# A decoder layer's mixer: the mLSTM norm taken ahead of the last modulation slabs, and idle memory lent to seven weight loads

## What was changed

It has four parts.

- Memory: six units (`EARLY_UNITS`) are loaded into three slots at 154 to 166 KiB, as soon as the input is normalised; the four-KiB piece at 104.25 takes one value unit after the first three slabs. The two stages S5 and MASK then join at units 32 and 46, not 27 and 45. What lay at 154 to 166 KiB (gate biases, `wq`, `wglu`) is loaded later, after the eighth gate unit. `pf` and `msq` change places.
- VectorE: fewer slabs ahead of the mLSTM's division and norm, and three row maxima of the fox attention inside the norm; the last six slabs come behind the norm.
- TensorE: the mLSTM numerators move from behind step 14 to ahead of the fox scores of step 13, and its transposes from step 15 to step 14.
- GpSimd takes the output gate's half between pair loads 5 and 6 in place of behind the last; ScalarE's exponentials no longer wait for the last slab, since `pf` is off its buffer.

```diff
--- before.py
+++ after.py
@@ -138,12 +138,17 @@
                [82.0, 86.0, 160.0],
                [116.25, 120.25],
                [42.0, 46.0, 146.0],
-               [124.25 + 4 * i for i in range(5)] + [104.25]]
-STAGE_JOIN = [0, 27, 45, 60, 65, 69, 80]
-RING_STAGE, S5_STAGE, MASK_STAGE, KEY_STAGE, SCORE_STAGE, SLAB_STAGE, LAST_STAGE = range(len(STAGE_SLOTS))
+               [124.25 + 4 * i for i in range(5)] + [104.25],
+               [154.0, 158.0, 162.0], [104.25]]
+STAGE_JOIN = [0, 32, 46, 60, 65, 69, 80]
+(RING_STAGE, S5_STAGE, MASK_STAGE, KEY_STAGE, SCORE_STAGE, SLAB_STAGE, LAST_STAGE,
+ EARLY_STAGE, LENT_STAGE) = range(len(STAGE_SLOTS))
 SLOT_KIB = [_kib for _stage in STAGE_SLOTS for _kib in _stage]
 STAGE_FIRST = [sum(len(_stage) for _stage in STAGE_SLOTS[:_n]) for _n in range(len(STAGE_SLOTS))]
 SLOT, ROUND, BEFORE, STAGE = {}, {}, {}, {}
+
+EARLY_UNITS = {("f", 0): 0, ("g", 0): 1, ("g", 1): 2, ("fk", 2): 0, ("g", 6): 1, ("g", 7): 2}
+LENT_UNIT = ("mv", 2)
 
 
 def _assign_slots():
@@ -156,9 +161,14 @@
                 new = [STAGE_FIRST[stage] + i for i in range(len(STAGE_SLOTS[stage]))]
                 queue = new + queue
                 stage_of.update({slot: stage for slot in new})
-        slot = min(queue, key=lambda i: DONE[user[i]] if i in user else 0)
-        queue.remove(slot)
-        queue.append(slot)
+        if u in EARLY_UNITS or u == LENT_UNIT:
+            stage = LENT_STAGE if u == LENT_UNIT else EARLY_STAGE
+            slot = STAGE_FIRST[stage] + EARLY_UNITS.get(u, 0)
+            stage_of[slot] = stage
+        else:
+            slot = min(queue, key=lambda i: DONE[user[i]] if i in user else 0)
+            queue.remove(slot)
+            queue.append(slot)
         rounds[slot] = rounds.get(slot, 0) + 1
         SLOT[u], ROUND[u], BEFORE[u], STAGE[u] = slot, rounds[slot], user.get(slot), stage_of[slot]
         user[slot] = u
@@ -190,6 +200,8 @@
 SLAB_SEM = _free[:NFIRST_SLABS]
 LOADS_BEFORE = {STAGE_FIRST[S5_STAGE] + _k: 1 for _k in range(KB)}
 LOADS_BEFORE.update({_sem: 1 for _sem in SLAB_SEM})
+LOADS_BEFORE.update({STAGE_FIRST[SLAB_STAGE] + _n: 2 for _n in range(3)})
+LOADS_BEFORE[STAGE_FIRST[LAST_STAGE]] = 1
 
 
 def bcast(ap, n):
@@ -294,7 +306,7 @@
         pm = at("pm", [P, MH, NT, TOK], F32, 126.25)
         tx = at("state_products_x", [P, 2, 4, CH, OCH], F32, 130.25)
         ty = at("state_products_y", [P, 2, 4, CH, OCH], F32, 132.25)
-        pf = at("pf", [P, NPAIR, L], F32, 130.25)
+        pf = at("pf", [P, NPAIR, L], F32, 126.25)
         pt = at("pt", [P, 2, L], F32, 136.25)
         ctmp = at("ctmp", [P, 2, L], F32, 126.25)
         pb = at("pb", [P, 2, TOK], F32, 142.25)
@@ -318,7 +330,7 @@
         hall = at("hall", [TOK, MW], F32, 173.5)
         qr = at("qr", [MD, MH, TOK], F32, 175)
         qblk = at("qblk", [P, NPAIR, P], F32, 176)
-        msq = at("msq", [TOK, MW], F32, 126.25)
+        msq = at("msq", [TOK, MW], F32, 132.25)
         xown = at("xown", [P, KB, TOK], F32, 177.5)
 
         mt = at("mt", [P, 3, HALF], F32, 16)
@@ -360,7 +372,8 @@
         s_mixw = sem("mixer_weights_loaded")
         s_mfb = sem("output_gate_query_bias_loaded")
         s_x = [sem(f"x_loaded{i}") for i in range(XPIECES)]
-        loaded = [sem(f"slot_loaded{i}") for i in range(len(SLOT_KIB))]
+        loaded = [sem(f"slot_loaded{i}") for i in range(STAGE_FIRST[EARLY_STAGE])]
+        loaded += [loaded[STAGE_FIRST[SLAB_STAGE] + n] for n in range(3)] + [loaded[STAGE_FIRST[LAST_STAGE]]]
         s_pair = [sem(f"slab_pair_loaded{i}") for i in range(len(PAIR_KIB))]
         s_mod0 = loaded[STAGE_FIRST[S5_STAGE]:]
         w_mm = sem("unit_multiplied")
@@ -536,6 +549,10 @@
             def load(u):
                 if BEFORE[u] is not None:
                     sy.wait_ge(w_mm, DONE[BEFORE[u]])
+                elif STAGE[u] == EARLY_STAGE:
+                    sy.wait_ge(s_xn, KB)
+                elif STAGE[u] == LENT_STAGE:
+                    sy.wait_ge(s_slabd, 3)
                 elif STAGE[u] == S5_STAGE:
                     sy.wait_ge(s_ymm, 1)
                 elif STAGE[u] == MASK_STAGE:
@@ -663,15 +680,17 @@
                     load_pair(0)
             G.tensor_scalar(c_(PK), c_(PK), 1.0, None, ALU.mult).then_inc(s_apow, 1)
 
-            for r in range(1, len(PAIR_SLOT)):
+            for r in range(1, 6):
+                load_pair(r)
+            pool.wait_ge(s_mo, 1)
+            G.tensor_scalar(mofq[0:TOK, :], mofq[0:TOK, :], 0.5, 0.5, ALU.mult, ALU.add).then_inc(s_mos, 1)
+            for r in range(6, len(PAIR_SLOT)):
                 load_pair(r)
 
             def gate(b):
                 pool.wait_ge(s_gt, b + 1)
                 G.tensor_scalar(gates[:, b], gates[:, b], 0.5, 0.5, ALU.mult, ALU.add).then_inc(s_gs, 1)
 
-            pool.wait_ge(s_mo, 1)
-            G.tensor_scalar(mofq[0:TOK, :], mofq[0:TOK, :], 0.5, 0.5, ALU.mult, ALU.add).then_inc(s_mos, 1)
             gate(0)
             gate(1)
             gate(2)
@@ -819,13 +838,8 @@
             link(A(lf[:], lf[:], ACT.Exp, scale=-1.0))
             A(lf[:], lf[:], ACT.Ln, bias=1.0).then_inc(s_ln, 1)
             evac(6)
-            act.dma_start(wq[:], t_in["wq"]).then_inc(s_mixw, 16)
-            act.dma_start(wglu[:], t_in["wglu"]).then_inc(s_mixw, 16)
             act.dma_start(bv[:], t_in["bv"]).then_inc(s_mixw, 16)
             act.dma_start(ng[:], t_in["ng"]).then_inc(s_mixw, 16)
-
-            act.wait_ge(s_xn, KB)
-            act.dma_start(gates[:], t_in["gate_bias"]).then_inc(s_gbias, 16)
             conv_tanh(0)
             evac(7)
 
@@ -841,6 +855,11 @@
             A(y5[:], ydu[:], ACT.Gelu_apprx_tanh).then_inc(s_y5l, 1)
             conv_tanh(1)
             evac(8)
+            act.wait_ge(s_mixw, 32)
+            act.wait_ge(w_mm, DONE[("g", 7)])
+            act.dma_start(wq[:], t_in["wq"]).then_inc(s_mixw, 16)
+            act.dma_start(gates[:], t_in["gate_bias"]).then_inc(s_gbias, 16)
+            act.dma_start(wglu[:], t_in["wglu"]).then_inc(s_mixw, 16)
 
             A(mofq[0:TOK, :], mofq[0:TOK, :], ACT.Tanh, scale=0.5).then_inc(s_mo, 1)
             conv_tanh(2)
@@ -860,11 +879,11 @@
             gate_tanh(1)
             act.wait_ge(s_mvar, 1)
             A(mrms[:], mrms[:], ACT.Sqrt, bias=epst[0:TOK, 0:1], scale=1.0 / MD).then_inc(s_mstd, 1)
-            act.wait_ge(s_slabd, NSLAB)
             for i in range(NPAIR):
                 act.wait_ge(s_fm, i + 1)
                 A(pf[:, i], ps[FOX_BANK[i]][:], ACT.Exp, bias=nmx[:, i:i + 1], accum_out=rsum[:, i:i + 1]
                   ).then_inc(s_fe, 1)
+            act.wait_ge(s_slabd, NSLAB)
             fox_copy(0)
             fox_copy(1)
             gate_tanh(2)
@@ -1208,7 +1227,7 @@
                 n = s - NFULL
                 dve.wait_ge(s_vmm, n + 1)
                 if kind == "mv":
-                    dve.wait_ge(s_mixw, 64)
+                    dve.wait_ge(s_mixw, 32)
                     V.tensor_tensor(vm[:, t, :, 0:MD], ps[step_bank(s)][:, 0:MW].rearrange("p (h n) -> p h n", n=MD),
                                     bv[:, 0].rearrange("p (h n) -> p h n", n=MD), ALU.add).then_inc(s_vev, 1)
                 else:
@@ -1290,7 +1309,7 @@
                                 pm[:, 2 * q:2 * q + 2].rearrange("p h j t -> p (h j t)"), ps[4 + q][:],
                                 ALU.mult).then_inc(s_mp, 1)
             value_out(12)
-            slabs(22, 26)
+            slabs(22, 24)
             gate_bias(1)
 
             dve.wait_ge(s_glut, 1)
@@ -1302,9 +1321,8 @@
                 ins = V.tensor_scalar(ys[:, i].rearrange("p (c j) -> p j c", j=CH),
                                       pb[:, i].rearrange("p (j c) -> p j c", j=CH), 0.5, None, ALU.mult)
             ins.then_inc(s_ys, 1)
-            slabs(26, 28)
+            slabs(24, 26)
             value_out(13)
-            slabs(28, NSLAB)
 
             dve.wait_ge(s_mnum, 1)
             num = ps[6][0:TOK, 0:MH * (MD + 1)].rearrange("p (h n) -> p h n", n=MD + 1)
@@ -1317,7 +1335,21 @@
             link(V.tensor_tensor(msq[:], hall[:], hall[:], ALU.mult))
 
             V.tensor_reduce(mrms[:], msq[:].rearrange("p (h n) -> p h n", n=MD), AX.X, ALU.add).then_inc(s_mvar, 1)
-            value_out(14)
+
+            def fox_max(i):
+                dve.wait_ge(s_fs, i + 1)
+                b = ps[FOX_BANK[i]]
+                link(V.tensor_tensor(b[:, L - P:L], b[:, L - P:L], foxmask, ALU.add))
+                V.tensor_reduce(nmx[:, i:i + 1], b[:], AX.X, ALU.max, negate=True).then_inc(s_fm, 1)
+
+            def fox_normal(i):
+                dve.wait_ge(s_fe, i + 1)
+                link(V.reciprocal(rinv[:, i:i + 1], rsum[:, i:i + 1]))
+                V.tensor_scalar(pf[:, i], pf[:, i], rinv[:, i:i + 1], None, ALU.mult).then_inc(s_fn, 1)
+
+            fox_max(0)
+            fox_max(1)
+            fox_max(2)
             dve.wait_ge(s_mstd, 1)
             link(V.reciprocal(mrms[:], mrms[:]))
```

(31 more changed lines are left out.)

## The program it belongs to

```python
mod = silu(c) @ mod_w + mod_b            # 1024 -> 6*1024: shifts, scales, gates
h = rmsnorm(x, norm1_g) * (1 + sc1) + sh1
z = h @ w_in + b_in                      # S5 u, mLSTM qk/v/o/i/f, fox q/k/v/f, 3 x 1024 gates
y_s5 = s5(u) @ w_up_s5                   # state space, GELU, GLU
y_m  = (sigmoid(o) * headnorm(mlstm(q, k, v, i, f)) * norm_g) @ w_up_mlstm   # 4 heads of 96
y_f  = softmax(q k^T + F_t - F_s, causal) v @ w_up_fox                       # 6 heads of 64
x = x + g1 * ((g_s5 * y_s5 + g_m * y_m + g_f * y_f) @ w_out)
h = rmsnorm(x, norm2_g) * (1 + sc2) + sh2
x = x + g2 * ((silu(h @ w1) * (h @ w3)) @ w2)    # hidden 2816
return rmsnorm(x, final_g)
```

## Baseline

| | us |
|---|---|
| timed runs | 329.0 and 344.61, median 336.8 |
| the profiled execution: its time | 329.0 |
| its span, slowest core (cores: 320.9 to 327.5) | 327.5 |
| TensorE matmul busy | 286.2 (87%) |
| VectorE busy | 163.1 (50%) |
| ScalarE busy | 74.6 (23%) |
| GpSimd busy | 43.2 (13%) |
| transfers | 97.78 MB, mean 299 GB/s |
| the chain that ended last, by engine | TensorE 50%, DMA 23%, SyncE's queue 10%, VectorE 7%, issue 5% |

### One profiled run, no edit

One profiled execution on the slowest core, in us unless ns is written; L12 is line 12 of the kernel. 1 busy time (PEld: TensorE's weight loads), 2 busy tenths in 40 slices (PEclk: granted clock), 3 DMA queues, 4 the chain that ended last, 5 costly groups with the idle time before them and its releaser, 6 DMA issues.

```text
span 327.5 us, 4384 instructions; the slowest of 8 cores (320.9 to 327.5 us)
## 1 busy us (share of the span) xinstructions
PE 286.2 (87%) x1346; PEld 140.0 (43%) x1346; DVE 163.1 (50%) x368; ACT 74.6 (23%) x145; POOL 43.2 (13%) x86
## 2 busy tenths in 40 slices
PE   8999985999799999999999990499899999997673
PEld 2343331455533434556653640345553433453332
DVE  4459987899999588925344326702342000000004
ACT  0663443343414340003000001504020210320001
POOL 1530000857100000000000200001022000000000
PEclk9999999799979999997999997599999999999997
DMA  6999999999977999999999999979999999999940
GB/s 154 312 339 334 334 315 316 332 339 305 320 223 206 287 310 319 302 333 320 328 314 338 320 332 328 324 265 265 305 327 320 343 322 325 338 327 315 315 162 32
DMA packets 28319, 97.78 MB, mean 299 GB/s; under 512 B 3285, under 2 KB 4383, under 8 KB 27274
## 3 DMA queue, kind: packets, MB, share of 16 engines
q1 hardware_dynamic: 22610, 81.21, 76.8%
q0 software_dynamic: 3520, 12.85, 11.9%
q10 hardware_dynamic: 2168, 3.46, 4.0%
HBM read 96.72 MB, written 0.26 MB: 296 GB/s over the span
## 4 chain that ended last, share of the span: by engine, by line
PE 50%; DMA 23%; SPq 10%; DVE 7%; issue 5%; ACT 2%; DVEq 0%; ACTq 0%; POOLq 0%
PE bank L1501 20%; PE bank L1490 12%; DMA mod<-in_mod_first 10%; PE bank L1473 9%; DMA slab_pair<-in_mod_late 8%; SPq L553 7%; DMA slot_rows<-in_w 5%; SPq L561 2%; PE bank L1641 2%; DVE slab_pair L1079 2%; PE bank L1575 1%; PE bank L1565 1%; ACT hkr L775 1%; PE bank L1684 1%; PE bank L1429 1%
## 5 line engine op out<-in xcount | busy, mean ns | idle before, releaser
L1501 PE MATMUL bank<-slot_rows,h 128*64 128x512 f32 x224 | 53.0, 606 | 3.6 <-ACT hkr L775 2.3
L1473 PE MATMUL bank<-slot_values,h 128*128 128x384 f32 x128 | 45.7, 513 | 0.0
L1079 DVE SCALAR_TENSOR_TENSOR slab_pair<-slab_pair,cfb 128x1024 f32<-128x1024 f32 x24 | 28.3, 1219 | 26.5 <-DMA slab_pair<-in_mod_late 26.5
L1490 PE MATMUL bank<-h,slot 128*128 128x512 f32 x80 | 38.1, 631 | 3.1 <-DVE uj L1155 3.1
L1473 PEld LDWEIGHTS bank<-slot_values,h 128*128 128x128 f32 x128 | 25.1, 201 | 17.7 <-issue 3.8
L1501 PEld LDWEIGHTS bank<-slot_rows,h 128*64 128x64 f32 x224 | 16.7, 136 | 34.7 <-issue 34.7
L1501 PE MATMUL bank<-slot_rows,a 128*64 128x256 f32 x176 | 23.6, 387 | 7.1 <-DMA slot_rows<-in_w 6.8
L1490 PEld LDWEIGHTS bank<-h,slot 128*128 128x128 f32 x80 | 15.8, 203 | 24.5 <-issue 24.4
L1448 PE MATMUL bank<-h,slot 128*128 128x512 f32 x48 | 22.5, 605 | 3.0 <-ACT h L728 2.7
L654 POOL DMA_DIRECT2D slab_pair<-in_mod_late x12 | 8.7, 724 | 97.1 <-DVE slab_pair L1079 90.7
L1079 DVE SCALAR_TENSOR_TENSOR mod<-mod,cfb 128x1024 f32<-128x1024 f32 x16 | 18.9, 1221 | 4.3 <-DMA mod<-in_mod_first 4.2
(11 more groups left out here) (283 smaller groups left out, 349.2 us busy)
## 6 DMA issues: line engine op xcount, KB each, us to landing
slot_rows<-in_w SPq DMA_DIRECT2D x54, 512.0 KB, 18.4
slot_rows<-in_w_in SPq DMA_DIRECT2D x24, 512.0 KB, 16.7
slab_pair<-in_mod_late POOLq DMA_DIRECT2D x12, 1024.0 KB, 12.2
mod<-in_mod_first SPq DMA_DIRECT2D x8, 1024.0 KB, 23.9
slot_gate_query<-in_w SPq DMA_DIRECT2D x16, 384.0 KB, 16.9
slab<-in_mod_late SPq DMA_DIRECT2D x8, 512.0 KB, 17.0
slot_rows<-in_up SPq DMA_DIRECT2D x8, 512.0 KB, 29.8
slot_rows<-in_out SPq DMA_DIRECT2D x8, 512.0 KB, 26.7
```

Source lines behind the costliest of these rows:

```text
L1079: return V.scalar_tensor_tensor(out=src, in0=src, scalar=1.0, in1=cfb[:], op0=ALU.mult, op1=ALU.mult, accum_out=modc[:, i:i + 1])
L1473: ins = mm(ps[step_bank(s)][:, 0:MW], h[:, k, i * P:(i + 1) * P], unit_view(u)[:, k % VK], start=(k == 0), stop=(k == KB - 1))
L1490: ins = mm(ps[step_bank(s)][:], unit_view(u)[:, k], h[:, k], start=(k == 0), stop=(k == KB - 1))
L1501: ins = mm(ps[bank][TOK * e:TOK * e + TOK, 0:n], tokens, unit_view(u)[:, e, c0:c0 + n], start=first, stop=last)
```

## On the chip

Change in run time: -1.8%.

The changed kernel is faster: its time is 0.982 of the time before, 95% interval 0.9783 to 0.9856. The best timed run was 329.0 us before and 322.91 us after; the profiled execution took 323.46 us, with a span of 321.9 us, and its cores 317.3 to 321.9 us (before 320.9 to 327.5). The interval reaches past 0.98, so whether the gain is over 2% is not settled.

A forecast was written before the change was run, and what follows sets the result against it. The weight stream, 329 GB/s unhindered, bounds the kernel. Gains of 1.1 and 3.5 us (85 to 105), little of up to 3.8 (105 to 160) and 3.9 (208 to 233) make 9 us off 329.0: 320 us, range 314 to 327.

The forecast's parts named there:

- the weight stream bounds the kernel: Whole kernel: the stream of weights, 97.78 MB in 327.5 us, sets the time, at 329 GB/s where nothing holds it.
- The second dip: 208 to 233 us, after a 14.2 us wait for the last value step: the new order frees its slots sooner, 3.9 us.
- The first dip: 85 to 105 us, load queue without free memory: seven loads into idle memory cover the missing 1.5 MB, 1.1 and 3.5 us.
- the middle: 105 to 160 us: up to 3.8 us could be gained; the forecast counted little of it.
- what the stream gains stays gained: End of the kernel: transfers pace it, so time the stream gains earlier is kept; no size of its own.
- The first term: Gain at 85 to 105 us from seven loads into idle memory, 1.1 and 3.5 us, taken whole.
- The rival of late weights: Query product: late query, gate and GLU weights hold TensorE, the 208 to 233 us dip returns, 330 us; slower had 0.06.

## Afterwards

### Why the prediction was right in direction and half wrong in its sum

The main cause of the gain is the new order of the engines: VectorE's norm of the mLSTM and its row maxima of the fox attention no longer wait behind the last modulation slabs, so that the last value step frees its memory before the load queue is empty. The stream's hole at 208 to 233 us goes, 278 to 323 GB/s on the slowest core, 3.4 us. With the order changed and no memory lent, the mean span of the cores went, on one chip, from 320.8 to 317.8 us in one set of runs and from 320.2 to 317.7 in another; lending memory on top of that gave 1.9 us more (315.8), and lending memory alone 0.5 us, with an error of 0.4.

That the order gives the larger part is shown by these runs. Which part of the order gives how much is not: with two slab pairs put back ahead of the norm the kernel took 317.8 +- 0.6 us, 2.0 more than the changed kernel, yet 2.5 less than with the lending alone (320.3), and the parts that make up this rest were not tried one by one.

**That the weight stream bounds the kernel: right.** From 213 to 302 us the changed kernel moves 308 to 330 GB/s in every window that was read. The mixer ended 13.1 us sooner, the last weights landed 5.6 us sooner, and only that reached the end. The rest became idle time of TensorE, busy 42.2 us of 233 to 280 in place of 45.9.

**The second dip, at 208 to 233 us, taken at 3.9 us: right on the slowest core, cause and size.** It measured 3.4 us there. TensorE's 10.4 us wait ahead of the mLSTM's transposes is gone, a 3.46 us wait for the fox probabilities behind it that the prediction did not name, and with them SyncE's 14.2 us wait for the value step. With two slab pairs put back ahead of the norm the wait (10.0 us) and the hole returned (161 GB/s at 213 to 223 us, where the changed kernel has 326 on the same chip at a like granted clock); with one pair put back TensorE waited 3.4 us and the time was 315.1 us, no longer than the changed kernel's.

**The first dip, at 85 to 105 us, taken whole at 4.6 us with a little of the middle: wrong, this is the term that failed.** The prediction took the 3.67 MB of seven lent loads as more than enough to cover 1.5 MB, and wrote that nothing is added but a few waits. Measured, 85 to 105 us gained 0.94 MB, 2.9 us, and 105 to 140 us lost 0.37 MB, 1.1 us: 0.57 MB or 1.7 us in all. Three things were wrong or left out in the sum. The seven loads are 3.15 MB: five of 512 KB, one of 384 (a value unit) and one of 128 (the gate rows). They put the queue five units ahead when S5's stage opens, at unit 32 in place of 27, and those five, two value units and three gate units, are 2.36 MB. And the memory that is lent belonged to the query weights, the GLU weights and the gate biases; these 1.34 MB were loaded in the very hole that was to be filled, at 106 to 117 us, and now are asked for at 125 us, where the stream is full. What remains is 1.0 MB of lead, an estimate of 3.1 us at 329 GB/s from the sizes of those loads, of which 1.7 us were measured. With only four loads lent and these weights back at 104 us the stretch behind 105 us was full (302 and 329 GB/s), but 95 to 105 us fell to 196 GB/s and the mean span was 317.2 us, 1.4 above the changed kernel's: the displaced loads are part of the bill, and how large a part was not separated. Their loads, before and then changed (KB each, us to landing):

```profile
gates<-in_gate_bias ACTq DMA_DIRECT2D x1, 768.0 KB, 9.2
...
wq<-in_wq ACTq DMA_DIRECT2D x1, 288.0 KB, 5.1
...
wglu<-in_wglu ACTq DMA_DIRECT2D x1, 256.0 KB, 6.0
```

```profile
wglu<-in_wglu ACTq DMA_DIRECT2D x1, 256.0 KB, 14.0
```

The GLU weights take 14.0 us to land in place of 6.0. The Trainium skill ("DMA: Bandwidth & Descriptors", section "Issuing engines are not separate DMA queues") says that transfers started by ScalarE, SyncE or GpSimd end up on the same 16 engines and interleave; the trace agrees, with 14.0 against 6.0 us. A load that is moved to another queue or another time is therefore to be booked twice in such a sum: as bytes that come in where it goes, and as bytes that are missing where it was.

**That what the stream gains stays gained, since transfers pace the end: wrong as a rule.** It holds only when no later wait for memory stands still. With the lending alone the stream was full up to 105 us and then gave nearly all of it back: SyncE waited 17.0 us for the value step, and the stream stood at 24 GB/s from 213 to 218 us. The first term depended on the second, and the sum added them as if each stood alone.

**The rival of late weights that hold TensorE, a returning second dip and 330 us: its first step happened in small, the rest did not.** The GLU weights landed at 139.9 us, and TensorE, which waits for them together with the query weights, stood idle 0.56 us until then:

```profile
140.17 1.20 PE L1642 MATMUL bank<-cx,wq 128*96 128x64 f32 x12 [0.56 <-DMA wglu<-in_wglu]
```

Six of the eight cores had this wait, 0.3 to 0.9 us, and with the lending alone one core waited 2.8 us. It did not bring the second dip back. The last slab pair was later, at 202.3 us in place of 197.0, and cost a 10.4 us wait of SyncE with enough transfers queued to bridge it.

**Size.** I took 9 us off 329.0 and gave a gain over 2% a chance of 0.68; the ratio gives 1.8%, 5.9 us. The sum was read on the slowest core, whose second hole was the deepest of all: over all eight cores the stream had 286.6 GB/s at 85 to 140 us and 306.2 at 208 to 233 before, 300.5 and 323.5 after, which is 2.3 and 1.3 us at 329 GB/s, against 4.2 us in the mean of the spans (323.8 to 319.6). By this count the first dip gave more than the second, while in the experiments the order gave more than the lending. No profile of the kernel before was taken on the experiments' chip, so the two counts cannot be set side by side.

What stays open: the 0.5 us by which the spans differ beyond the two holes, what each part of the order gives, and the exact price of two slab pairs ahead of the norm.

### What to carry to other kernels

Where a stream of loads sets the end, price a change by the bytes missing in each stretch, and follow the queue to its next wait for memory: a gain ahead of a fixed release is handed back there, so release first, buffers second. Memory that is idle because something else is loaded into it later is not free: the displaced load has bytes and a place in the stream too. Work on the compute path is worth moving only until the slots that it frees come before the queue is dry; here one slab pair put back ahead of the norm made no difference.

### What the runs showed of the hardware

A slower TensorE cost nothing under a full stream. With the order alone, in one run, cores 0 and 3 took 319.3 and 319.6 us, though core 0 had a mean granted clock of 0.81 in the feed-forward part (between the two levels, 1.2 and 2.4 GHz) and core 3 the full 2.4. The same window, core 0 and then core 3:

```profile
233.00:280.00 47.00, 47.00 (x192) 16.86 (x192) 5.88 (x13) 4.65 (x8) 3.56 (x2) 0.81 1.01 331
```

```profile
233.00:280.00 47.00, 39.43 (x187) 13.15 (x183) 1.93 (x3) 5.64 (x8) 0.00 (x0) 1.00 1.00 332
```

TensorE is busy all 47 us on one and 39.4 on the other; the stream moves 331 and 332 GB/s. The lower clock went by pairs of cores: in this window core 1 had 0.81 as well, and core 2, of the same die as core 3, had 1.00.

It is not free where the stream waits for TensorE. In one run of the changed kernel, core 4 had a granted clock of 0.69 to 0.81 from 140 to 208 us; its stream then fell to 249 GB/s, with no wait for the norm, and it took 328.4 us:

```profile
208.00:233.00 25.00, 24.45 (x95) 13.02 (x95) 6.06 (x11) 5.00 (x12) 1.17 (x3) 0.81 0.73 249
```

The granted clock also fell while TensorE was busy. In the changed kernel it was 0.51 at 178 to 184 us, nearly all of it at 1.2 GHz, though the six microseconds ahead of that had been fully busy at 1.00, and pairs of score matmuls went from 1.12 to 2.07 us. The window and two lines of TensorE's timeline:

```profile
178.00:184.00 6.00, 6.00 (x8) 1.96 (x8) 2.43 (x5) 4.31 (x7) 0.00 (x0) 0.51 0.99 320
```

```profile
176.95 1.12 PE L1699 MATMUL bank<-nft,selp 10*128 10x512 f32 x2
...
179.97 2.07 PE L1699 MATMUL bank<-nft,selp 10*128 10x512 f32 x2
```

In the kernel before, the low clock stood at the 10.4 us wait instead (0.55 at 200 to 208 us, 0.50 at 208 to 213), and the value step behind it took 6.2 us against 5.3 in the changed kernel. I did not test what brought it down in either place.
